# Zero stores in the cross attention, and weight conversions in the first phase and the cross attention

**Trace summary.** How to read it: one execution, slowest core, us unless ns; L and a number is a source line. 1 busy time by engine, 2 the same in 40 slices (tenths; PEclk the granted TensorE clock), 3 DMA queues, 4 the chain that set the end, 5 groups by cost and what they waited for, 6 DMA issues and landing times.

```text
span 3240.2 us, 49000 instructions; the slowest of 8 cores (3202.9 to 3240.2 us)
## 1 busy us (share of the span) xinstructions
PE 1933.8 (60%) x14020; PEld 1203.7 (37%) x14020; DVE 1224.7 (38%) x3149; ACT 1185.7 (37%) x2461; POOL 776.2 (24%) x892
## 2 busy tenths in 40 slices
PE   0477777754577889950687888850057767676000
PEld 0243433422344455520355555530045555455000
DVE  4366666652111111111456556653012223223333
ACT  0355656542245567721344444420022223223000
POOL 3265565650000000010122222213411010010222
PEclk9999999976889999975799999875578888898555
DMA  4433323229999999976122221113599999998898
GB/s 148 133 74 69 79 66 76 72 56 165 194 194 186 186 171 186 172 166 189 40 82 82 82 82 72 60 40 129 175 313 309 318 319 319 323 303 294 261 283 280
DMA packets 165441, 546.81 MB, mean 169 GB/s; under 512 B 19264, under 2 KB 44480, under 8 KB 155968
## 3 DMA queue, kind: packets, MB, share of 16 engines
q0 software_dynamic: 46272, 221.27, 31.3%
q1 hardware_dynamic: 86656, 204.94, 21.8%
q10 hardware_dynamic: 32256, 117.45, 9.4%
HBM read 412.52 MB, written 243.27 MB: 202 GB/s over the span
## 4 chain that ended last, share of the span: by engine, by line
DMA 36%; PE 25%; DVE 16%; issue 10%; ACT 6%; POOL 4%; ACTq 1%; DVEq 1%; SPq 1%; POOLq 0%; PEldq 0%
DMA ys_s<-s_yt 13%; DMA s_r_b<-rout_s 7%; PE bank L959 3%; DMA s_xo<-out 3%; DMA out<-s_xo 3%; PE bank L1769 3%; PE bank L945 3%; PE bank L946 3%; PE bank L1357 3%; PE bank L984 2%; PE bank L420 2%; PE bank L1316 2%; DMA xs_s<-s_hsb,s_pos 2%; DMA s_hsb<-hm_s 1%; DVE s_qc_b L1403 1%
## 5 line engine op out<-in xcount | busy, mean ns | idle before, releaser
L996 ACT ACTIVATE s_PTt<-bank,s_rsk 128x512 bf16<-128x512 f32 (+1 forms) x576 | 355.1, 651 | 283.1 <-PE bank L946 128.2
L420 PE MATMUL bank<-s_w_all,s_xT 128*128 128x512 bf16 (+1 forms) x1280 | 314.5, 404 | 22.9 <-ACT s_xT L508 16.0
L1769 PE MATMUL bank<-s_XsT,s_wall 128*128 128x256 bf16 x2048 | 273.7, 297 | 82.1 <-DVE s_XsT L1820 75.8
L1769 PEld LDWEIGHTS bank<-s_XsT,s_wall 128*128 128x128 bf16 x2048 | 216.5, 106 | 145.4 <-issue 92.5
L945 PE MATMUL bank<-s_QT,s_KTn 128*128 128x512 bf16 (+1 forms) x576 | 217.4, 377 | 43.8 <-DVE s_KTr L825 43.7
L959 PE MATMUL bank<-s_Vaug,s_PTt 128*128 128x129 bf16 x2112 | 226.9, 226 | 25.3 <-ACT s_PTt L996 25.1
L959 PEld LDWEIGHTS bank<-s_Vaug,s_PTt 128*128 128x128 bf16 x2112 | 167.9, 100 | 153.6 <-issue 53.7
L1834 DVE COPY s_yt<-bank 128x512 f32<-128x512 f32 x128 | 88.4, 691 | 301.6 <-DMA ys_s<-s_yt 281.5
L420 PEld LDWEIGHTS bank<-s_w_all,s_xT 128*128 128x128 bf16 x1280 | 129.4, 104 | 192.3 <-issue 82.6
L1726 POOL DMA_INDIRECT s_wall<-ewb_all,s_widx x64 | 63.9, 998 | 545.4 <-PE bank L1778 530.8
L1778 PE MATMUL bank<-s_wall,s_actT 128*128 128x512 bf16 x512 | 137.2, 402 | 93.7 <-DVE s_actT L1827 83.4
(11 more groups left out here) (321 smaller groups left out, 4018.1 us busy)
## 6 DMA issues: line engine op xcount, KB each, us to landing
ys_s<-s_yt ACTq DMA_DIRECT2D x128, 512.0 KB, 16.8
xs_s<-s_zt SPq DMA_DIRECT2D x64, 512.0 KB, 30.5
s_xrow<-xs_s SPq DMA_DIRECT2D x128, 256.0 KB, 18.2
s_xt<-x SPq DMA_DIRECT2D x32, 512.0 KB, 4.7
ewb_all<-ew_g POOLq DMA_DIRECT2D x32, 512.0 KB, 14.0
ewb_all<-ew_u POOLq DMA_DIRECT2D x32, 512.0 KB, 14.3
ewb_all<-ew_d POOLq DMA_DIRECT2D x32, 512.0 KB, 14.7
s_x2t<-x SPq DMA_DIRECT2D x32, 512.0 KB, 31.7
```

The costliest lines, as they stand in the source:

```text
L420: mm = pe.matmul(B[key][:, 0:n], lhsT=xT[b][:, c, :], rhs=w_all[:, c, a:a + n], start=(c == 0), stop=(c == 7))
L996: act.activation(out=PTt[m % 4][:, 0:n], in_=B[key][:, 0:n], func=AF.Exp, scale=rsk[:, j, h:h + 1]).then_inc(*B.empties(key))
L1769: mm = pe.matmul(B[key][:, k * TS:(k + 1) * TS], lhsT=wgu[k][:, c, fc * 128:(fc + 1) * 128], rhs=XsT[b][:, c, :], start=(c == 0), stop=(c ...
```

**Starting point.**

| | us |
|---|---|
| median of 3 runs | 3218.79 |
| range of the runs | 3215.35 to 3223.47 |
| profiled execution: span of its slowest core | 3240.2 |
| profiled execution: spans of all cores | 3202.9 to 3240.2 |
| TensorE busy | 1933.8 (60%) |
| VectorE busy | 1224.7 (38%) |
| ScalarE busy | 1185.7 (37%) |
| GpSimd busy | 776.2 (24%) |

**Reference program.**

```python
def reference(x, mem, positions, ...):          # x (8, 4096, 1024) float32
    h = rms_norm(x, attn_norm_g)
    c_q, c_kv, k_pe, rq, rk, rv, rg = split(h @ w_in)
    a_out = mla_group(c_q, c_kv, k_pe, ...)     # causal attention, 4 heads
    r_out = retention_group(rq, rk, rv, rg, ...)
    x = x + concatenate([a_out, r_out]) @ w_out
    x = x + memory_cross_attention(rms_norm(x, cross_norm_g), rms_norm(mem, mem_norm_g), ...)
    return x + hierarchical_moe(rms_norm(x, moe_norm_g), ..., w_gate, w_up, w_down)
```

**Patch.** The zero stores go from the latent attention to the cross attention, two behind each tile's load. The 96 conversions are issued 1 and 2 by turns for each tile of the first phase (48) and of the cross attention (48). In the first phase, tile loads are issued one tile earlier. In the latent attention the buffers of `r_b` and `x_t` become six each, with loads four tiles ahead; `w_out` is staged through four buffers instead of two and waited for at the first projection instead of at the head of the phase. Indices that only follow the number of buffers are cut.

```diff
+        keep = Sigs(nc, es)
...
+        d_wb = keep.soft("ew_cast", 2)
+        casts = [0]
+        def cast_experts(k):
+            for n in range(casts[0], min(96, casts[0] + k)):
+                if n >= 2:
+                    pool.wait_ge(*d_wb[n % 2](16 * (n // 2)))
+                pool.dma_start(out=ewb_all[rows(n // 3), (n % 3) * 2048:(n % 3 + 1) * 2048], in_=ew_d[n % 3][rows(n // 3), :]).then_inc(*d_wb[n % 2].up(16))
+            casts[0] = min(96, casts[0] + k)
...
                 def pa_sp():
+                    def load(t):
...
+                    load(0)
+                    load(1)
                     for t, st in order:
-                        if st == 0:
...
+                        if st == 2 and t + 2 < NT:
+                            load(t + 2)
...
                 def pa_pool():
+                    for t in range(2):
+                        pool.dma_start(out=xb[t][:], in_=x_d[rows(t), :]).then_inc(*d_xb[t].up(16))
...
                         elif st == 2:
+                            if t + 2 < NT:
+                                pool.wait_ge(*B.full(("xT", t)))
+                                pool.dma_start(out=xb[b][:], in_=x_d[rows(t + 2), :]).then_inc(*d_xb[b].up(16))
+                            cast_experts(1 + t % 2)
                             if t >= 2:
                                 pool.wait_ge(*B.full(("qkT", t - 2)))
...
-                zt = p2("zt", [128, 2, 1024], BF16)
-                stage = p2("stage2_", [128, 1024], F32, 2)
+                stage = p2("stage2_", [128, 1024], F32, 4)
...
-                x_t, r_b = p2("x2t", [128, 1024], F32, 3), p2("r_b", [128, 512], BF16, 2)
+                x_t, r_b = p2("x2t", [128, 1024], F32, 6), p2("r_b", [128, 512], BF16, 6)
...
                 def pb_sp():
-                    per = NPOS // NT
+                    def load(t):
+                        if t >= 6:
+                            sp.wait_ge(*B.full(("aoT", t - 6)))
+                        sp.dma_start(out=r_b[t % 6][:], in_=rout_d[rows(t), :]).then_inc(*d_rb[t % 6].up(16))
+                        if t >= 6:
+                            sp.wait_ge(*d_x1o[t % 6](16 * (t // 6)))
+                        sp.dma_start(out=x_t[t % 6][:], in_=x_d[rows(t), :]).then_inc(*d_x1[t % 6].up(16))
+                    for t in range(4):
+                        load(t)
                     for ev in order:
                         if ev[0] == "out" and ev[2] == 0:
-                            t = ev[1]
...
-                            for r in range(t * per, (t + 1) * per, 256):
-                                sp.dma_start(out=xs_d[r:r + 256, :].rearrange("(p a) d -> p a d", a=2), in_=zt[:]).then_inc(*z_st.up(16))
+                            if ev[1] + 4 < NT:
+                                load(ev[1] + 4)
...
-                def pb_pool():
-                    cast = 0
-                    for ev in order:
-                        if ev[0] == "out" or (ev[0] == "qk" and ev[3] % 4 == 3):
...
                 def pb_pe():
...
-                    pe.wait_ge(*wo_ld.all())
-                    for s in wo_cast:
-                        pe.wait_ge(*s.all())
                     for ev in order:
+                        if ev == ("out", 0, 2):
+                            pe.wait_ge(*wo_ld.all())
+                            for s in wo_cast:
+                                pe.wait_ge(*s.all())
...
                 def p3_sp():
+                    per = NPOS // NT
                     for t, st in order:
                         if st == 0:
...
                             sp.dma_start(out=x1t[t % 5][:], in_=x1_d[rows(t), :]).then_inc(*d_x1[t % 5].up(16))
+                            if t == 0:
+                                sp.wait_ge(*z_mk(1))
+                            for r in range(t * per, (t + 1) * per, 256):
+                                sp.dma_start(out=xs_d[r:r + 256, :].rearrange("(p a) d -> p a d", a=2), in_=zt[:]).then_inc(*z_st.up(16))
+                    sp.wait_ge(*z_st.all())
...
                 def p3_pool():
+                    pool.memset(zt[:], 0.0).then_inc(*z_mk.up())
                     for t, st in order:
...
                         elif st == 9:
...
                             pool.dma_start(out=hm_d[rows(t), :], in_=hm_b[b][:]).then_inc(*d_hm[b].up(16))
+                            cast_experts(1 + t % 2)
```

More of the change, by code:

```diff
@@ L375, in pa_sp @@
                 def pa_sp():
-                    for t, st in order:
-                        if st == 0:
[L378 to L385, removed]
+                    def load(t):
+                        if t >= 2:
+                            sp.wait_ge(*ss(t - 1))
+                        sp.dma_start(out=xt[t % 2][:], in_=x_d[rows(t), :]).then_inc(*d_xt[t % 2].up(16))
+                        if t >= 4:
+                            sp.wait_ge(*qra(t - 3))
+                            sp.wait_ge(*B.empty(("k", t - 4)))
+                            sp.wait_ge(*B.empty(("a", t - 4)))
+                        sp.dma_start(out=tab[t % 4][:], in_=tab_d[:, t, :]).then_inc(*d_tab[t % 4].up(16))
+                    load(0)
+                    load(1)
+                    for t, st in order:
+                        if st == 2 and t + 2 < NT:
+                            load(t + 2)
                         elif st == 7:
@@ L730, in pa_pool @@
                 def pa_pool():
+                    for t in range(2):
+                        pool.dma_start(out=xb[t][:], in_=x_d[rows(t), :]).then_inc(*d_xb[t].up(16))
                     for t, st in order:
                         b, s1 = t % 2, sm1[t % 4]
[L733 to L737, removed]
+                        if st == 1:
                             pool.wait_ge(*row(5 * t + 1))
@@ L803, in phase_b @@
                 QT = p2("QT", [128, 4, 6, 128], BF16, 2)
-                zt = p2("zt", [128, 2, 1024], BF16)
-                z_mk, z_st, d_wb, d_q = sigs.new("zero_tile"), sigs.new("zeros_out"), sigs.soft("ew_cast", 2), sigs.new("q_in", 2)
+                d_q = sigs.new("q_in", 2)
                 w_ld, wo_ld = sigs.new("gain_ret"), sigs.soft("w_out")
                 gn = p2("gn", [128, 4])
-                stage = p2("stage2_", [128, 1024], F32, 2)
+                stage = p2("stage2_", [128, 1024], F32, 4)
                 sp.dma_start(out=gn[:], in_=gn_d[:, :]).then_inc(*w_ld.up(16))
@@ L815, in phase_b @@
                     pool.dma_start(out=w_out[:, c, :], in_=w_out_d[:, c, :]).then_inc(*wo_ld.up(16))
-                pool.memset(zt[:], 0.0).then_inc(*z_mk.up())
                 wo_cast = load_scaled([(w_out[:, c, :], w_out_d[:, c, :], gn[:, c - 4:c - 3], 1024) for c in range(4, 8)], stage, "p2")
@@ L830, in phase_b @@
                 aoT = p2("aoT", [128, 8, 128], BF16, 2)
-                d_x1, d_rb, d_x1o, pvd, rcs = sigs.new("x_res", 3), sigs.new("ret_in", 2), sigs.new("x1_out", 3), sigs.new("pv"), sigs.new("recip")
+                d_x1, d_rb, d_x1o, pvd, rcs = sigs.new("x_res", 6), sigs.new("ret_in", 6), sigs.new("x1_out", 6), sigs.new("pv"), sigs.new("recip")
                 def outs(tiles):
@@ L910, in pb_sp @@
                             sp.dma_start(out=QT[i % 2][:].rearrange("p t c n -> p t (c n)"), in_=q_d[:, 4 * i + 8:4 * i + 12, :]).then_inc(*d_q[i % 2].up(16))
-                    sp.wait_ge(*z_st.all())
-                def pb_pool():
-                    cast = 0
-                    for ev in order:
-                        if ev[0] == "out" or (ev[0] == "qk" and ev[3] % 4 == 3):
[L917 to L923, removed]
                 def pb_pe():
@@ L969, in pb_pe @@
                                 pe.wait_ge(*B.empty(("pv", i, 3, s)))
-                                pe.wait_ge(*d_rb[b](16 * (t // 2 + 1)))
+                                pe.wait_ge(*d_rb[t % 6](16 * (t // 6 + 1)))
                                 evacuated(("aoT", t))
@@ L975, in pb_pe @@
                                 for c in range(4):
-                                    mm = pe.transpose(out=pv[:, 4 + c, :], in_=r_b[b][:, c * 128:(c + 1) * 128], identity=ident_bf[:])
+                                    mm = pe.transpose(out=pv[:, 4 + c, :], in_=r_b[t % 6][:, c * 128:(c + 1) * 128], identity=ident_bf[:])
                                 mm.then_inc(*B.fills(("aoT", t)))
@@ L999, in pb_act @@
                             act.wait_ge(*B.empty(("o1", t)))
-                            act.dma_start(out=x1_d[rows(t), :], in_=x_t[t % 3][:]).then_inc(*d_x1o[t % 3].up(16))
+                            act.dma_start(out=x1_d[rows(t), :], in_=x_t[t % 6][:]).then_inc(*d_x1o[t % 6].up(16))
                     for s in d_x1o:
@@ L1032, in pb_dve @@
                             key, cs = ("o%d" % hh, t), slice(hh * 512, hh * 512 + 512)
-                            dve.wait_ge(*d_x1[t % 3](16 * (t // 3 + 1)))
+                            dve.wait_ge(*d_x1[t % 6](16 * (t // 6 + 1)))
                             dve.wait_ge(*B.full(key))
```

(8 more changed lines are left out.)

**Outcome.** Faster: a run takes 1.0% less time than it did.

The kernel after takes 3194.8 us (median of 22 runs, 3157.7 to 3261.2), against 3223.4 us for 22 runs of the kernel before. The ratio is 0.9896, 95% interval 0.9874 to 0.9918, or about 33 us less. The ratio leaves out slow executions, in three of which, of the kernel after, one die was granted a clock of 0.74 to 0.77 instead of some 0.83; the medians and ranges hold them all. The profiled execution has a span of 3193.4 us on its slowest core, at the median of its runs; that of the kernel before, 3240.2 us, lies 17 us above the median of its runs, so the profiles show a larger gain (47 us) than the runs.

What follows compares the result with a forecast made beforehand. Full DMA engines were taken to bound the latent attention, while cross attention had room on average but ran in bursts. 3219 - 160 (attention) + 15 (first phase) + 70 (cross attention) = 3144 us, range 3075 to 3215 us.

Steps and rivals of the forecast that it cites:

- The attention was limited by DMA, and 160 us can be had: Latent attention: DMA engines full (0.99 busy); removing conversions and zero stores, with deeper buffers, takes back 160 us of TensorE's idle time.
- the later wait for the output weights: Head of the latent attention: no longer waiting there for the output weights takes back 20 us of TensorE's idle time.
- The first phase loses 15 us: First phase: 48 issues on GpSimd, about 0.5 us each, ahead of an operation others wait for, cost about 15 us.
- Cross attention loses 70 us on every core: Cross attention: bursts of conversions and zero stores in groups of five tiles cost 70 us over six or seven groups.
- two tens a group: Cross attention: 10 us a group for GpSimd's waits for conversions and 10 us for late loads, over six or seven groups.

**Why the prediction missed.**

The forecast was a gain of 75 us, 160 from the latent attention less 15 for the first phase and 70 for the cross attention. The measured gain is about 33 us, 1.04% (0.82 to 1.26%). The main cause of what was measured: the attention became 147 us shorter once its DMA work left, and the part that arrived in the cross attention gave much of it back, because conversions, zero stores, loads and stores fall there in the same burst, once for each group of five tiles: 61 us in the mean, 75 us on the slower core of each pair of neighbours (cores 0 and 1, 2 and 3, ...), and the slowest core is what counts.

- **The attention was limited by DMA, and 160 us can be had: right in the mechanism; the size was partly luck.** It fell from 693.5 to 546.4 us and the way to it, from the first phase's last row transpose, by 4 us, 151 in all. TensorE's wait for retention outputs, 103.6 us before, was gone. With the deeper buffers alone, and all the DMA work left in place, the kernel took 1.0019 times the time of before: attention and gap behind it took 830 us (823 before). So the work taken away, not the earlier loads, is what gained; whether it would have gained without the deeper buffers was not run. Not all of it had to go: with the zero stores put back alone, and with 48 conversions spread evenly over the attention, it stayed at 547 us. The sum took 160 us from idle time alone. In the profiles of the slowest cores idle time fell by 115 us in the attention (153 to 39), and the later wait for the output weights gave some 4 us instead of 20. The rest was not in the sum, which took TensorE's busy time as fixed: over the whole attention it fell from 538.6 us at a mean granted clock of 0.90 (757 to 1449 us before) to 512.1 us at 0.97 (778 to 1329 us after).
- **The first phase loses 15 us: right in kind, short in size.** It lost 23 us. The issues stand on GpSimd ahead of additions that others wait for; with them put behind the additions the phase took 561 us, as before. The sum had only the conversions; the load of the row tile, moved ahead of the same additions, costs about 10 us of it (572 us without conversions).
- **Cross attention loses 70 us on every core, from 10 us a group of five tiles for GpSimd's waits and 10 for late loads: this is the step that failed.** First in its own working: two tens a group over six or seven groups are 120 to 140 us, and the sum entered 70, one ten a group. Then in its reasons: with two conversions in flight the loads hardly cost anything (ScalarE's wait for them grew from 7.9 to 12.6 us in all), while VectorE's wait for GpSimd's norm grew from 31.5 to 111.6 us. That the phase lost 61 us in the mean, near the 70 entered, is luck. And above all it took one loss for all cores, where the metric is the slowest: the phase lost 75 us on the slower core of a pair, 47 on the faster, and 88 on the slowest core of the profile. Another 11 us came behind it, up to the first gather of expert weights, which the sum did not have (13 on the slower cores); with the conversions elsewhere these were 0 to 3 us. For the slower cores the parts add up to -149 for the attention and the way to it, +2 for the weights behind it, +23, +75 and +13, or -36 us, near the 33 measured; with the means it would be -56.
- **A reason that looked certain from the trace, and fell.** GpSimd's 135 us of waits for conversions suggested that the wait was the cost. With eight conversions in flight it vanished, and the phase still took 627 us in the mean: ScalarE now waited 100.5 us for the tiles' loads. With the same 48 conversions issued at another stage of the tile, in the same phase at the same mean DMA share (0.64, 0.59 after), it took 588 us on every core and the kernel 0.9674 of the time of before. Zero stores without conversions cost nothing there (586 us), conversions without zero stores 20 us (605.5), both together 61: the burst is the cause.

Why one core of a pair loses more was not taken apart: no run with only one core of a pair at work was made. Nor were the 12 us that the experts gained in the mean; the profiled execution of the kernel before was 17 us slower than its median run, so they may not come from the change.

**What to carry to other kernels.**

A phase with a mean DMA share of 0.2 has room on average; whether it has room where the new transfers go is read from stretches as short as its own pattern, here 10 us of a 90 us period. Moving DMA work is first a question of place: the same 48 conversions, in the same phase with the same zero stores, came with a loss of 61 us in the burst of the group's other transfers and of 3 us away from it. Where the metric is the slowest of eight cores, a loss is counted on the core that it hits hardest. A wait that the profile shows may be only where the shortage comes out, and an experiment that takes it away tells.

**What the runs showed of the hardware.**

**In the burst one core of a pair of neighbours lost more than the other.** In the four kernels that kept the conversions in that burst (the kernel after; the same with the zero stores put back into the attention, with eight conversions in flight, and with the first phase's issues behind the additions), the core of a pair that entered the cross attention second, by 1.5 to 18 us counted from each core's own start, was the slower one there, by 15 to 37 us, in all 16 pairs. With the conversions elsewhere no pair differed by more than 4.3 us. The traces do not show how far apart two cores start. The Trainium skill, HBM Reference, Specifications (TRN2), states that the two cores of a pair share the bandwidth of one memory domain. If neighbours are such a pair, the gap within neighbours agrees; that this sharing is the cause was not isolated.

**A tile's load landed later when more conversions were in flight.** With eight conversions in flight a load of 512 KB landed after 18.7 us in the median, with two after 11.0 us (3.9 us before, 5.0 with the conversions at another stage). The Trainium skill, DMA: Bandwidth & Descriptors, Queues, rings and completion order, states that a DMA engine goes round-robin between its queues, packet by packet; the slower landing agrees with it.

**Issuing a DMA from GpSimd took its time on that engine's chain.** An issue takes 0.52 to 0.64 us in the traces, and 30 loads and 48 conversions ahead of an addition made the phase 23 us longer; behind the additions they made it no longer (561 us). In the first phase, from 160 to 700 us on the slowest core, GpSimd waited for none of their transfers.
